# Output projection of an attention layer: first weight unit loaded one stage earlier, first operands made in halves, low halves on VectorE

## The chip, the core and the metric

The kernel runs on one core of a Trainium2 chip. A core has five engines, each with its own instruction queue: TensorE (PE in the rows; its weight loads have rows of their own, PEld), VectorE (DVE), ScalarE (ACT), GpSimd (POOL) and SyncE (SP), which here only issues DMA transfers. They meet through semaphores. On-chip memory is SBUF (128 partitions); TensorE writes its sums to PSUM. The metric is the device time of one execution in microseconds (us); lower is better.

## The reference, cut to what matters

The model is a two-layer decoder over 1024 prompt tokens and 8 x 4 sample tokens, 1056 columns in all. The second layer's attention ends in an output projection, whose result is scaled by a gate and added to the residual:

```python
o = sparse_attend(q, k_sel, v_sel, valid)
return o @ w_o, (k, v, ki)
...
out, (kk, vv, kki) = attn_fn(j, h)
x = x + gt * out
```

Here `o` has 1024 features for each of the 1056 tokens and `w_o` is 1024 x 1024, in 32-bit floats. A dense feed-forward network follows.

## The kernel before

The attention of layer 2 is a row of stages, each a block that all engines leave together: the prompt's attention (`prompt_attention_phase`), the samples' attention (`sample_attention_phase`), and the output projection (`output_projection_phase`). After it come the feed-forward network and a final norm.

**Samples' stage.** Eight samples are worked in four groups of two. Their keys and values come page by page into a ring of four places, which `chunk_places` maps to free memory: to `xT` (the residual, parked in DRAM meanwhile), to pieces of the big buffer `arena`, and to `kvx`. When the third group is through (`o_ready` at 3), SP loads the residual back into `xT` in eight transfers (L1776) and waits for all of them before the stage ends (L1733). In the end VectorE copies the last group's output into `oT` (L1892).

**Output projection.** TensorE multiplies at full precision by splitting each operand into a rounded high half and the low rest: `hhi`, `hlo` of the attention output `oT`, and `whi`, `wlo` of the weights. A product is then three matmuls: high by high, low by high, high by low (L1990, L1991, L1992). The weights come in 4 units of 256 output features (`u`), 1 MB each, in two buffers `raw`. The columns are 3 chunks of 352 (`ch`). A unit has 6 tiles (2 blocks of 128 features by 3 chunks), and a tile is 8 row blocks (`k`) x 3 = 24 matmuls into one PSUM bank.

Who makes what, in program order of each engine:

- SP loads units 0 and 1 as soon as the stage begins, units 2 and 3 when a low half has freed a buffer (L1954).
- ScalarE makes the high halves: `hhi` of chunk 0 (L1960), then `whi` of unit 0 (L1966), `hhi` of chunk 1, `whi` of unit 1, `hhi` of chunk 2, `whi` of units 2 and 3.
- GpSimd makes all four `wlo` (L1974), `raw` minus `whi`.
- VectorE makes the three `hlo` (L2000), `oT` minus `hhi`, and then adds each finished tile to the residual (L80 to L86).
- TensorE waits for a whole `wlo` before a unit, and in unit 0 for the `hlo` of each chunk before that chunk's first tile.

**Prompt's attention and its buffer.** The stage keeps attention weights of several pairs of heads at once in `arena`, in slots that `units(h)` gives out and `probs` turns into addresses; `before(h)` works out from overlapping slots which earlier pair must be read out first. One fifth of the pairs have the slots from 24 on.

Of the kernel before, what the change touches and what calls it, by code (L numbers as in the profile page):

```python
# [14 lines left out]
ACT = mybir.ActivationFunctionType  # L15
# [1458 lines left out]
def prompt_attention_phase(nc, c, d):  # L1474
# [6 lines left out]
    with ExitStack() as ctx:  # L1481
# [246 lines left out]
def sample_attention_phase(nc, c, d):  # L1728
# [4 lines left out]
    with ExitStack() as ctx:  # L1733
# [5 lines left out]
        qb = c.arena[:, 36 * QU:37 * QU].rearrange("p (r b n) -> p r b n", r=2, b=NB)  # L1739
# [194 lines left out]
def output_projection_phase(nc, c, d):  # L1934

    NU = 4
    with ExitStack() as ctx:
# [18 lines left out]
        @block.scalar
        def _(act):
            def output_hi(ch):
                col = slice(ch * CH, (ch + 1) * CH)
                act.activation(hhi[:, :, col], c.oT[:, :, col], ACT.Copy).then_inc(o_hi, 1)  # L1960
            output_hi(0)
            for u in range(NU):
                act.wait_ge(raw_ready[u % 2], 16 * (u // 2 + 1))
                if u >= 2:
                    act.wait_ge(ready, 6 * (u - 1))
                act.activation(whi[:, u % 2, :], raw[:, u % 2, :], ACT.Copy).then_inc(w_hi, 1)  # L1966
                if u + 1 < NCH:
                    output_hi(u + 1)

        @block.gpsimd  # L1970
        def _(pool):
            for u in range(NU):
                pool.wait_ge(w_hi, u + 1)
                pool.tensor_tensor(wlo[:, u % 2, :], raw[:, u % 2, :], whi[:, u % 2, :].bitcast(F32), ALU.subtract).then_inc(w_lo, 1)  # L1974

        @block.tensor
        def _(pe):
            for u in range(NU):
                pe.wait_ge(w_lo, u + 1)
                hi = whi[:, u % 2, :].rearrange("p (k m) -> p k m", k=KD)  # L1980
                lo = wlo[:, u % 2, :].rearrange("p (k m) -> p k m", k=KD)
                for q in range(6):
                    m, ch = divmod(q, NCH)
                    if u:
                        pe.wait_ge(added, 6 * u + q - 5)
                    elif m == 0:
                        pe.wait_ge(o_lo, ch + 1)
                    col, w = slice(ch * CH, (ch + 1) * CH), slice(m * P, (m + 1) * P)
                    for k in range(KD):
                        pe.matmul(c.ps[:, q, 0:CH], hi[:, k, w], hhi[:, k, col], start=(k == 0), stop=False)  # L1990
                        pe.matmul(c.ps[:, q, 0:CH], lo[:, k, w], hhi[:, k, col], start=False, stop=False)  # L1991
# [113 lines left out]
def build(nc, d):  # L2105
    with ExitStack() as ctx:
# [38 lines left out]
        with ExitStack() as actx:  # L2145
# [6 lines left out]
            c.small_ready = c.new_sem("sa_small_ready")  # L2152
            c.kvx = None
            with ExitStack() as pctx:
# [115 lines left out]
```

## Time and profile before

| | us |
|---|---|
| median of 3 runs | 2565.94 (2565.53 to 2567.43) |
| profiled execution, its time | 2571.24 |
| profiled execution, its span | 2569.6 |
| TensorE busy in the span | 2393.0 (93%) |
| output projection: first instruction to last matmul's start | 1647.29 to 1753.1 |

The profile is one execution, so sums are made against 2571.24 us and then carried over to the median. In the rows, times are us from the span's start. A row of the timeline is: start, duration, engine, line of the kernel, operation, what is written <- what is read, shapes, count, and in brackets how long the engine was idle before it and what released it. A row of the waits is: engine and what it was to make, <- what it waited for, total us, number of times, longest. A row of the stretches gives the stretch, its length, the busy time (and number of instructions) of PE, PEld, DVE, ACT and POOL, then the granted TensorE clock as a share of 2.4 GHz, the busy share of the DMA engines and GB/s. The durations of matmuls overlap, so their pace is read from start to start.

### The profile page before, as it was taken

To read this page: it belongs to the slowest core of one execution; us is meant where nothing else is said; L and a number is where in the kernel's file an instruction comes from. 1 tells how busy PE (TensorE), PEld (TensorE's weight loads), DVE (VectorE), ACT (ScalarE), POOL (GpSimd) and SP (SyncE) were. 2 spreads that over 40 slices of the span, in tenths; PEclk is the share of its full clock that TensorE was granted. 3 is DMA by queue.
4 is the path that set the end of the run, shared out by engine and by line. 5 is a ranking of instruction groups with operands and counts; after the bars stand their busy time and mean duration, and the time that the engine had idled before them with its cause. 6 is when DMAs were issued, how large, how long until landed. Compare 5 with 4: busy or idle time off the path is not lost. (4 is left out here: it accounts for less than half of the span.)

```text
span 2569.6 us, 39663 instructions
## 1 busy us (share of the span) xinstructions
PE 2393.0 (93%) x14980; PEld 2061.4 (80%) x14980; DVE 1151.9 (45%) x2605; ACT 670.6 (26%) x1193; POOL 573.5 (22%) x404
## 2 busy tenths in 40 slices
PE   4889999999999998989969996698999999999997
PEld 3679999999999965366624443497999999999995
DVE  6664333333333352668835662415533333333336
ACT  2151111111111042567346671204211111111102
POOL 2203122211222005100045652210222112221111
PEclk8999999999999999989989998899999999999998
DMA  9712111011111034063130048501210111111101
GB/s 403 285 68 82 50 49 46 22 46 49 49 49 49 0 126 121 9 222 108 37 92 13 20 129 271 210 1 50 83 41 25 49 49 49 49 49 49 49 0 68
DMA packets 69172, 206.60 MB, mean 80 GB/s; under 512 B 9588, under 2 KB 31636, under 8 KB 56532
## 3 DMA queue, kind: packets, MB, share of 16 engines
q1 hardware_dynamic: 58992, 185.20, 20.1%
q0 software_dynamic: 6080, 15.19, 1.8%
q10 hardware_dynamic: 4004, 4.96, 0.6%
q8 instruction: 57, 0.93, 0.1%
q14 instruction: 39, 0.32, 0.0%
HBM read 188.52 MB, written 16.13 MB: 80 GB/s over the span
## 5 line engine op out<-in xcount | busy, mean ns | idle before, releaser
L748 PE MATMUL ps<-f_hhi,f_whi 128*128 128x352 f32 x2112 | 682.6, 323 | 3.6 <-DVE f_hlo L295 3.6
L749 PE MATMUL ps<-f_hhi,f_wlo 128*128 128x352 f32 x2112 | 676.8, 320 | 0.0
L750 PE MATMUL ps<-f_hlo,f_whi 128*128 128x352 f32 x2112 | 676.5, 320 | 0.0
L718 POOL TENSOR_TENSOR f_wlo<-f_raw,f_whi 128x2048 fp32r<-128x2048 f32 x62 | 285.2, 4602 | 1224.4 <-ACT f_whi L677 1040.8
L80 DVE SCALAR_TENSOR_TENSOR xT<-ps,mod,xT 128x352 f32<-128x352 f32 (+1 forms) x552 | 314.1, 572 | 206.5 <-PE ps L770 121.4
L748 PEld LDWEIGHTS ps<-f_hhi,f_whi 128*128 128x128 f32 x2112 | 396.0, 188 | 7.6 <-DVE f_hlo L295 6.5
L749 PEld LDWEIGHTS ps<-f_hhi,f_wlo 128*128 128x128 f32 x2112 | 397.0, 188 | 0.0
L750 PEld LDWEIGHTS ps<-f_hlo,f_whi 128*128 128x128 f32 x2112 | 395.7, 187 | 0.0
L768 PE MATMUL ps<-f_ahi,f_whi 128*128 128x352 f32 x1056 | 340.6, 323 | 0.0
L769 PE MATMUL ps<-f_ahi,f_wlo 128*128 128x352 f32 x1056 | 338.3, 320 | 0.0
L770 PE MATMUL ps<-f_alo,f_whi 128*128 128x352 f32 x1056 | 338.0, 320 | 0.0
L677 ACT ACTIVATE f_whi<-f_raw 128x2048 fp32r<-128x2048 f32 x66 | 126.2, 1915 | 543.1 <-PE ps L770 414.8
L783 DVE TENSOR_TENSOR f1n_g<-f1n_sq,ps 128x352 f32<-128x352 f32 x66 | 34.4, 521 | 383.1 <-PE ps L750 382.4
L783 DVE TENSOR_TENSOR f0n_g<-f0n_sq,ps 128x352 f32<-128x352 f32 x66 | 34.4, 521 | 383.2 <-PE ps L750 382.4
L769 PEld LDWEIGHTS ps<-f_ahi,f_wlo 128*128 128x128 f32 x1056 | 198.4, 188 | 0.0
L768 PEld LDWEIGHTS ps<-f_ahi,f_whi 128*128 128x128 f32 x1056 | 198.0, 188 | 0.0
L770 PEld LDWEIGHTS ps<-f_alo,f_whi 128*128 128x128 f32 x1056 | 197.9, 187 | 0.0
L1686 POOL TENSOR_TENSOR arena<-arena,pa_rl 128x1024 f32<-128x1024 f32 (+7 forms) x128 | 144.0, 1146 | 162.8 <-DVE pa_rl L1671 162.7
L1091 PE MATMUL ps<-oT,ai_w 128*128 128x352 f32 x480 | 149.3, 468 | 1.2 <-ACT ai_rel L1248 1.2
L1661 DVE CUSTOM_DVE_ANT_0 arena<-ps,mb 128x1024 f32<-128x1024 f32 (+7 forms) x128 | 91.9, 755 | 86.8 <-PE ps L1596 86.3
L1091 PEld LDWEIGHTS ps<-oT,ai_w 128*128 128x128 f32 x480 | 90.4, 192 | 49.5 <-issue 4.2
L684 ACT ACTIVATE f1n_sq<-ps 128x352 f32<-128x352 f32 x66 | 30.6, 465 | 340.1 <-PE ps L750 340.1
(317 smaller groups left out, 2839.8 us busy)
## 6 DMA issues: line engine op xcount, KB each, us to landing
f_raw<-in_ffn SPq DMA_DIRECT2D x66, 1024.0 KB, 4.8
ada_raw<-in_ada SPq DMA_DIRECT2D x18, 2048.0 KB, 12.3
arena<-in_ckv SPq DMA_DIRECT2D x56, 256.0 KB, 3.2
xT<-in_ada SPq DMA_DIRECT2D x12, 1024.0 KB, 5.7
ai_w<-in_win SPq DMA_DIRECT2D x6, 1024.0 KB, 7.3
xT<-in_ckv SPq DMA_DIRECT2D x24, 256.0 KB, 2.7
xT<-in_xT SPq DMA_DIRECT2D x8, 528.0 KB, 7.7
x<-xT SPq DMA_DIRECT2D x8, 528.0 KB, 13.8
```

The source lines that it names most:

```text
L80: ins = dve.scalar_tensor_tensor(out=x, in0=psum[:, 0:n], scalar=gate[:, 0:1], in1=x, op0=ALU.mult, op1=ALU.add)
L677: act.activation(whi[:, a, :], raw[:, a % 2, :], ACT.Copy).then_inc(w_hi, 1)
L718: pool.tensor_tensor(wlo[:, a, :], raw[:, a % 2, :], whi[:, a, :].bitcast(F32), ALU.subtract).then_inc(w_lo, 1)
L748: pe.matmul(c.ps[:, bank, 0:CH], hi[:, k, side, :], hhi[:, k, col], start=(k == 0), stop=False)
L749: pe.matmul(c.ps[:, bank, 0:CH], lo[:, k, side, :], hhi[:, k, col], start=False, stop=False)
L750: last = pe.matmul(c.ps[:, bank, 0:CH], hi[:, k, side, :], hlo[:, k, col], start=False, stop=(k == KD - 1))
L768: pe.matmul(c.ps[:, q % 6, 0:CH], hi[:, k, w], ahi[:, k, col], start=(k == 0), stop=False)
L769: pe.matmul(c.ps[:, q % 6, 0:CH], lo[:, k, w], ahi[:, k, col], start=False, stop=False)
L770: last = pe.matmul(c.ps[:, q % 6, 0:CH], hi[:, k, w], alo[:, k, col], start=False, stop=(k == 1))
L1091: ins = pe.matmul(c.ps[:, n % 4, 0:CH], wt[:, k, job[1] * P:(job[1] + 1) * P], h[:, k, cols(job[2])], start=(k == 0), stop=(k == KD - 1))
L1661: dve.tensor_tensor_reduce(out=probs(i, 2 * sp + a, 0, L), in0=src, in1=c.mb[:, MB0[q]:MB0[q] + L], scale=-SCALE, scalar=-NEG, op0=ALU.add ...
L1686: pool.tensor_tensor(p, p, rl[:, s // 2 % 4, r:r + 1].to_broadcast([P, (pairs[i][0] + 1) * P]), ALU.mult).then_inc(p_ready, 1)
```

## The change

Three things change in the output projection, and one in how memory is given out.

1. The first weight unit is loaded in the samples' stage, ahead of the eight loads of the residual, into a buffer `up3` that lives from the prompt's stage to the end of the projection. It then serves as one of the two weight buffers.
2. `whi` of unit 0 and `hhi` of chunk 0 are made in two halves of row blocks (k 0 to 3, k 4 to 7) in turn, likewise their low halves; in the first tile TensorE waits before k = 0 and again before k = 4.
3. GpSimd has no work in the stage; VectorE makes `wlo` as well. Those of units 2 and 3 stand between its residual additions.
4. To make room, `arena` is 4 slots shorter. Pairs with h % 5 == 3 and more than 4 blocks keep half of their weights in `up3`, and a quarter of the ring's second place is there too.

```diff
@@ prompt_attention_phase
         def units(h):
+            n = pairs[h // 2][0] + 1
+            if h < 24 and h % 5 == 3 and n > 4:
+                return set(range(24, 32))
             base = 8 * (h % 5) if h < 24 else (32, 34, 36, 24, 26)[(h - 24) % 5]
-            return set(range(base, base + pairs[h // 2][0] + 1))
+            return set(range(base, base + n))
...
         def probs(i, g8, k0, w):
-            at = min(units(2 * i + g8 // G)) * QU + (pairs[i][0] + 1) * P * (g8 % G) + k0
+            h, g, n = 2 * i + g8 // G, g8 % G, (pairs[i][0] + 1) * P
+            if h < 24 and h % 5 == 3 and n > 4 * P:
+                at = n * (g % 2) + k0
+                return c.up3[:, at:at + w] if g >= 2 else pr[:, 24 * QU + at:24 * QU + at + w]
+            base = min(units(h))
+            at = (base if base < 28 else base - 4) * QU + n * g + k0
             return pr[:, at:at + w]
@@ chunk_places
-            [at(4), at(12), at(20), at(28)],
+            [at(4), at(12), at(20), c.up3[:].rearrange("p (k n) -> p k n", k=4)],
             [at(0), at(8), at(16), at(24)],
-            [at(32)] + [c.kvx[:, 4 * u:4 * u + 4, :] for u in range(3)] if c.kvx is not None else None]
+            [at(28)] + [c.kvx[:, 4 * u:4 * u + 4, :] for u in range(3)] if c.kvx is not None else None]
@@ sample_attention_phase
             sp.wait_ge(o_ready, KVR // 2 + 1)
+            sp.dma_start(c.up3[:, :], d.wo[0]).then_inc(c.wo_ready[0], 16)
             for j in range(KD):
                 sp.dma_start(c.xT[:, j, :], d.x[j]).then_inc(x_back, 16)
@@ output_projection_phase
-        raw = sb("raw", [P, 2, UNIT])
+        raw1 = sb("raw1", [P, UNIT])
+        raw = [c.up3[:, :], raw1[:, :]]
...
-            for u in range(NU):
+            for u in range(1, NU):
                 if u >= 2:
-                    sp.wait_ge(w_lo, u - 1)
-                sp.dma_start(raw[:, u % 2, :], d.wo[u]).then_inc(raw_ready[u % 2], 16)
+                    sp.wait_ge(w_lo, u)
+                sp.dma_start(raw[u % 2], d.wo[u]).then_inc(raw_ready[u % 2], 16)
...
-            output_hi(0)
-            for u in range(NU):
-                act.wait_ge(raw_ready[u % 2], 16 * (u // 2 + 1))
-                if u >= 2:
-                    act.wait_ge(ready, 6 * (u - 1))
-                act.activation(whi[:, u % 2, :], raw[:, u % 2, :], ACT.Copy).then_inc(w_hi, 1)
-                if u + 1 < NCH:
-                    output_hi(u + 1)
-
-        @block.gpsimd
-        def _(pool):
-            for u in range(NU):
-                pool.wait_ge(w_hi, u + 1)
-                pool.tensor_tensor(wlo[:, u % 2, :], raw[:, u % 2, :], whi[:, u % 2, :].bitcast(F32), ALU.subtract).then_inc(w_lo, 1)
...
+            act.wait_ge(raw_ready[0], 16)
+            weight_hi(0, slice(0, HU))
+            output_hi(0, LOW)
+            weight_hi(0, slice(HU, UNIT))
+            output_hi(0, HIGH)
+            output_hi(1, FULL)
+            act.wait_ge(raw_ready[1], 16)
+            weight_hi(1, slice(0, UNIT))
+            output_hi(2, FULL)
+            for u in range(2, NU):
+                act.wait_ge(raw_ready[u % 2], 32)
+                act.wait_ge(ready, 6 * (u - 1))
+                weight_hi(u, slice(0, UNIT))
...
-                pe.wait_ge(w_lo, u + 1)
+                if u:
+                    pe.wait_ge(w_lo, u + 2)
...
-                    elif m == 0:
-                        pe.wait_ge(o_lo, ch + 1)
+                    elif m == 0 and ch:
+                        pe.wait_ge(o_lo, ch + 2)
...
+                        if u == 0 and q == 0 and k % HK == 0:
+                            pe.wait_ge(w_lo, k // HK + 1)
+                            pe.wait_ge(o_lo, k // HK + 1)
...
+            weight_lo(1, 0, slice(0, HU))
+            output_lo(1, 0, LOW)
+            weight_lo(2, 0, slice(HU, UNIT))
+            output_lo(2, 0, HIGH)
+            output_lo(3, 1, FULL)
+            output_lo(4, 2, FULL)
+            weight_lo(3, 1, slice(0, UNIT))
             for n in range(6 * NU):
+                if n % 6 == 0 and 0 < n < 6 * (NU - 1):
+                    weight_lo(n // 6 + 3, n // 6 + 1, slice(0, UNIT))
                 dve.wait_ge(ready, n + 1)
@@ build
+                c.up3 = actx.enter_context(nc.sbuf_tensor("up3", [P, UNIT], F32))
-                c.arena = kctx.enter_context(nc.sbuf_tensor("arena", [P, 39 * QU], F32))
+                c.arena = kctx.enter_context(nc.sbuf_tensor("arena", [P, 35 * QU], F32))
```

On ScalarE, at the start of the output projection, this stood in a row before (each row: line, operation, written <- read, shape, count):

```order
L1960 ACTIVATE wo_hhi<-oT 128x8x352
L1966 ACTIVATE wo_whi<-wo_raw 128x2048
L1960 ACTIVATE wo_hhi<-oT 128x8x352
L1966 ACTIVATE wo_whi<-wo_raw 128x2048
L1960 ACTIVATE wo_hhi<-oT 128x8x352
L1966 ACTIVATE wo_whi<-wo_raw 128x2048 x2
```

And this stands on ScalarE there now (`up` is the buffer `up3`):

```order
L1975 ACTIVATE wo_whi<-up 128x1024
L1972 ACTIVATE wo_hhi<-oT 128x4x352
L1975 ACTIVATE wo_whi<-up 128x1024
L1972 ACTIVATE wo_hhi<-oT 128x4x352
L1972 ACTIVATE wo_hhi<-oT 128x8x352
L1975 ACTIVATE wo_whi<-wo_raw 128x2048
L1972 ACTIVATE wo_hhi<-oT 128x8x352
L1975 ACTIVATE wo_whi<-up 128x2048
L1975 ACTIVATE wo_whi<-wo_raw 128x2048
```

The weights' first high half moved to the front, the first two operands come in halves, and chunk 1 is made ahead of unit 1's weights.

On VectorE, from the samples' last copy to the first residual additions, there stood before:

```order
L1892 COPY oT<-ps 64x2x8 x8
L1733 UNCONDITIONAL_BRANCH
L1995 UNCONDITIONAL_BRANCH
L2000 TENSOR_TENSOR wo_hlo<-oT,wo_hhi 128x8x352 x3
L80 SCALAR_TENSOR_TENSOR xT<-ps,mod,xT 128x352 x2
```

And now:

```order
L1901 COPY oT<-ps 64x2x8 x8
L1741 UNCONDITIONAL_BRANCH
L2014 UNCONDITIONAL_BRANCH
L2023 TENSOR_TENSOR wo_wlo<-up,wo_whi 128x1024
L2019 TENSOR_TENSOR wo_hlo<-oT,wo_hhi 128x4x352
L2023 TENSOR_TENSOR wo_wlo<-up,wo_whi 128x1024
L2019 TENSOR_TENSOR wo_hlo<-oT,wo_hhi 128x4x352
L2019 TENSOR_TENSOR wo_hlo<-oT,wo_hhi 128x8x352 x2
L2023 TENSOR_TENSOR wo_wlo<-wo_raw,wo_whi 128x2048
L80 SCALAR_TENSOR_TENSOR xT<-ps,mod,xT 128x352 x2
```

Three subtractions became seven, and unit 1's low half stands ahead of the first residual addition.

On SP, at the end of the samples' stage and the start of the projection, there stood before:

```order
L1776 DMA xT<-x 128x1056 x8
L1733 UNCONDITIONAL_BRANCH
L1949 UNCONDITIONAL_BRANCH
L1954 DMA wo_raw<-in_wo 128x2048 x4
```

And now:

```order
L1783 DMA up<-in_wo 128x2048
L1785 DMA xT<-x 128x1056 x8
L1741 UNCONDITIONAL_BRANCH
L1961 UNCONDITIONAL_BRANCH
L1966 DMA wo_raw<-in_wo 128x2048
L1966 DMA up<-in_wo 128x2048
L1966 DMA wo_raw<-in_wo 128x2048
```

One of the four weight loads moved ahead of the residual's eight.

## Rows read from the trace of the kernel before

**Rows 1.** The page, busy time of each engine, share of the span, instructions.

```profile
PE 2393.0 (93%) x14980; PEld 2061.4 (80%) x14980; DVE 1151.9 (45%) x2605; ACT 670.6 (26%) x1193; POOL 573.5 (22%) x404
```

**Rows 2.** The waits, 1640 to 1775 us, those that end at the projection's start.

```profile
PE ps L1990 <- POOL wo_wlo L1974: 13.5, 1, 13.5
PE ps L1990 <- DVE wo_hlo L2000: 0.6, 1, 0.6
```

**Rows 3.** The timeline of ScalarE, 1646 to 1662 us.

```profile
1647.31 2.55 ACT L1960 ACTIVATE wo_hhi<-oT 128x2816 fp32r<-128x2816 f32 x1 [9.26 <-PEq L1733]
1652.08 1.91 ACT L1966 ACTIVATE wo_whi<-wo_raw 128x2048 fp32r<-128x2048 f32 x1 [2.22 <-DMA wo_raw<-in_wo]
1653.90 2.53 ACT L1960 ACTIVATE wo_hhi<-oT 128x2816 fp32r<-128x2816 f32 x1
1656.34 1.89 ACT L1966 ACTIVATE wo_whi<-wo_raw 128x2048 fp32r<-128x2048 f32 x1
1658.14 2.54 ACT L1960 ACTIVATE wo_hhi<-oT 128x2816 fp32r<-128x2816 f32 x1
```

**Rows 4.** The timeline of VectorE, 1645 to 1680 us, without the residual additions.

```profile
1645.19 1.59 DVE L1892 COPY oT<-ps 64x16 f32<-64x16 f32 x8 [0.53 <-PE ps L1837]
...
1649.89 3.09 DVE L2000 TENSOR_TENSOR wo_hlo<-oT,wo_hhi 128x2816 fp32r<-128x2816 f32 x1 [3.11 <-ACT wo_hhi L1960]
1656.46 5.08 DVE L2000 TENSOR_TENSOR wo_hlo<-oT,wo_hhi 128x2816 fp32r<-128x2816 f32 x1 [3.48 <-ACT wo_hhi L1960]
...
1661.46 7.47 DVE L2000 TENSOR_TENSOR wo_hlo<-oT,wo_hhi 128x2816 fp32r<-128x2816 f32 x1
```

**Rows 5.** The timeline of GpSimd, 1640 to 1720 us.

```profile
1654.08 4.51 POOL L1974 TENSOR_TENSOR wo_wlo<-wo_raw,wo_whi 128x2048 fp32r<-128x2048 f32 x1 [35.10 <-ACT wo_whi L1966]
...
1658.55 7.42 POOL L1974 TENSOR_TENSOR wo_wlo<-wo_raw,wo_whi 128x2048 fp32r<-128x2048 f32 x1
1686.81 4.60 POOL L1974 TENSOR_TENSOR wo_wlo<-wo_raw,wo_whi 128x2048 fp32r<-128x2048 f32 x1 [20.83 <-ACT wo_whi L1966]
```

**Rows 6.** The timeline of TensorE's matmuls, 1658 to 1670 us.

```profile
1658.64 0.66 PE L1990 MATMUL ps<-wo_hhi,wo_whi 128*128 128x352 f32 x1 [13.49 <-POOL wo_wlo L1974]
...
1668.04 0.32 PE L1992 MATMUL ps<-wo_hlo,wo_whi 128*128 128x352 f32 x1
1668.98 0.43 PE L1990 MATMUL ps<-wo_hhi,wo_whi 128*128 128x352 f32 x1 [0.63 <-DVE wo_hlo L2000]
```

**Rows 7.** Stretches from the samples' end to the projection's end.

```profile
1645.20:1649.00 3.80, 0.00 (x0) 0.00 (x0) 1.36 (x8) 1.69 (x1) 0.00 (x0) 0.99 0.16 26
1649.00:1658.60 9.60, 0.00 (x0) 0.00 (x0) 5.23 (x2) 7.38 (x5) 4.53 (x2) 0.50 0.50 208
1658.60:1662.40 3.80, 3.75 (x13) 3.76 (x14) 3.80 (x2) 2.08 (x1) 3.80 (x1) 0.50 0.72 244
...
1668.90:1753.30 84.40, 84.31 (x528) 84.15 (x528) 15.26 (x38) 3.83 (x2) 9.21 (x2) 1.00 0.02 7
```

**Rows 8.** SP's timeline, 1620 to 1647 us: the loads of the residual.

```profile
1623.15 3.80 SPq L1776 DMA_DIRECT2D xT<-x  x8
```

**Rows 9.** SP's own waits, 1610 to 1646 us, the last one of the stage.

```profile
SPq L1733 <- DMA xT<-x: 8.9, 1, 8.9
```

**Rows 10.** Stretches of the samples' last group.

```profile
1627.00:1632.00 5.00, 0.67 (x13) 0.40 (x11) 3.96 (x12) 1.86 (x1) 0.00 (x0) 0.99 1.02 416
1632.00:1636.00 4.00, 3.50 (x19) 2.63 (x21) 0.97 (x2) 1.04 (x5) 0.00 (x0) 0.59 0.82 333
1636.00:1640.00 4.00, 4.00 (x34) 2.37 (x32) 0.08 (x1) 0.60 (x1) 0.00 (x0) 1.00 0.00 0
```

**Rows 11.** The tile of the raw weights: its four DMA transfers, issue to landing.

```profile
DMA to landing us min/median/max: 4.7/4.8/6.8
```

**Rows 12.** ScalarE's timeline, 1755 to 1770 us: ten narrower instructions in a run.

```profile
1755.98 4.90 ACT L247 ACTIVATE f1n_sq<-xT 128x352 f32<-128x352 f32 x10 [46.34 <-PEq L2118]
```

**Rows 13.** Line L802: VectorE's weight subtractions in the feed-forward network, min/median/max ns.

```profile
L802 DVE TENSOR_TENSOR f_wlo<-f_raw,f_whi x4: 2291/2291/2292, 154.8 to 1781.3; 128x2048 fp32r<-128x2048 f32 x4
```

More of the change, by code:

```diff
@@ L1738, in sample_attention_phase @@
         qbd, kn = c.qbd, c.kn
-        qb = c.arena[:, 36 * QU:37 * QU].rearrange("p (r b n) -> p r b n", r=2, b=NB)
+        qb = c.arena[:, 32 * QU:33 * QU].rearrange("p (r b n) -> p r b n", r=2, b=NB)
         vn = c.mb[0:NT, 0:2 * NB * 2 * P].bitcast(F32).rearrange("p (b n) -> p b n", b=NB)
@@ L1936, in output_projection_phase @@
     NU = 4
+    HK, HU = KD // 2, UNIT // 2
     with ExitStack() as ctx:
@@ L1947, in output_projection_phase, with output_hi, weight_hi @@
         block = ctx.enter_context(nc.Block())
+        FULL, LOW, HIGH = slice(0, KD), slice(0, HK), slice(HK, KD)
         @block.sync
         def _(sp):
-            for u in range(NU):
+            for u in range(1, NU):
                 if u >= 2:
-                    sp.wait_ge(w_lo, u - 1)
-                sp.dma_start(raw[:, u % 2, :], d.wo[u]).then_inc(raw_ready[u % 2], 16)
+                    sp.wait_ge(w_lo, u)
+                sp.dma_start(raw[u % 2], d.wo[u]).then_inc(raw_ready[u % 2], 16)
         @block.scalar
         def _(act):
-            def output_hi(ch):
+            def output_hi(ch, ks):
                 col = slice(ch * CH, (ch + 1) * CH)
-                act.activation(hhi[:, :, col], c.oT[:, :, col], ACT.Copy).then_inc(o_hi, 1)
-            output_hi(0)
-            for u in range(NU):
-                act.wait_ge(raw_ready[u % 2], 16 * (u // 2 + 1))
-                if u >= 2:
-                    act.wait_ge(ready, 6 * (u - 1))
-                act.activation(whi[:, u % 2, :], raw[:, u % 2, :], ACT.Copy).then_inc(w_hi, 1)
-                if u + 1 < NCH:
-                    output_hi(u + 1)
-        @block.gpsimd
-        def _(pool):
-            for u in range(NU):
-                pool.wait_ge(w_hi, u + 1)
-                pool.tensor_tensor(wlo[:, u % 2, :], raw[:, u % 2, :], whi[:, u % 2, :].bitcast(F32), ALU.subtract).then_inc(w_lo, 1)
+                act.activation(hhi[:, ks, col], c.oT[:, ks, col], ACT.Copy).then_inc(o_hi, 1)
+            def weight_hi(u, part):
+                act.activation(whi[:, u % 2, part], raw[u % 2][:, part], ACT.Copy).then_inc(w_hi, 1)
+            act.wait_ge(raw_ready[0], 16)
[11 more added lines that the diff above has]
+                weight_hi(u, slice(0, UNIT))
         @block.tensor
@@ L1996, in _, with output_lo, weight_lo @@
         def _(dve):
-            for ch in range(NCH):
+            def output_lo(n, ch, ks):
                 col = slice(ch * CH, (ch + 1) * CH)
-                dve.wait_ge(o_hi, ch + 1)
-                dve.tensor_tensor(hlo[:, :, col], c.oT[:, :, col], hhi[:, :, col].bitcast(F32), ALU.subtract).then_inc(o_lo, 1)
+                dve.wait_ge(o_hi, n)
+                dve.tensor_tensor(hlo[:, ks, col], c.oT[:, ks, col], hhi[:, ks, col].bitcast(F32), ALU.subtract).then_inc(o_lo, 1)
+            def weight_lo(n, u, part):
+                dve.wait_ge(w_hi, n)
+                dve.tensor_tensor(wlo[:, u % 2, part], raw[u % 2][:, part], whi[:, u % 2, part].bitcast(F32), ALU.subtract).then_inc(w_lo, 1)
+            weight_lo(1, 0, slice(0, HU))
[5 more added lines that the diff above has]
+            weight_lo(3, 1, slice(0, UNIT))
             for n in range(6 * NU):
+                if n % 6 == 0 and 0 < n < 6 * (NU - 1):
+                    weight_lo(n // 6 + 3, n // 6 + 1, slice(0, UNIT))
                 dve.wait_ge(ready, n + 1)
@@ L2152, in build @@
             c.small_ready = c.new_sem("sa_small_ready")
+            c.wo_ready = [c.new_sem("wo_raw_ready0"), c.new_sem("wo_raw_ready1")]
             c.kvx = None
```

4 lines of the change are left out of this document (2 added, 2 removed).

## The prediction, made before the changed kernel ran

> **What bounds the kernel now.** I read the page first: TensorE is busy for 93% of the span [rows 1], so a change outside its work can only win where TensorE stands still. The waits around the output projection name that place: one wait of 13.5 us, put down to GpSimd's first `wlo`, and a second, shorter one put down to VectorE's `hlo` [rows 2]. The timelines show how the first arises. ScalarE enters the stage at 1647.31 and rounds chunk 0, then waits 2.22 us for the weights, which land 4.8 us after their issue [rows 3, 11]. Rounding unit 0 takes 1.91 us [rows 3], GpSimd's subtraction another 4.51 us [rows 5], and TensorE starts at 1658.64 [rows 6]. I call 1647.31 t0 from here on; TensorE starts at t0 + 11.33.
>
> The second wait hides a larger fact. The three `hlo` have one shape and take 3.09, 5.08 and 7.47 us [rows 4]; GpSimd's second `wlo` takes 7.42 us where others take 4.51 and 4.60 [rows 5]. Lay the starts and ends side by side: `hlo` 1 starts at 1656.46, GpSimd's first subtraction ends at 1658.59, and 1658.59 + 3.0 = 1661.5 is where `hlo` 1 ends. GpSimd's second starts at 1658.55, and 1661.5 + 4.5 = 1666.0 is where it ends. `hlo` 2 starts at 1661.46, and 1666.0 + 3.0 = 1669.0 is where it ends, within 0.1 us. So these two kinds of instruction do not overlap at all: each waits until the other is done. VectorE's chain ends with GpSimd's inside it, and the third tile (first of chunk 2) starts only at 1668.98 = t0 + 21.67 [rows 6]. From there on TensorE runs 528 matmuls in 84.40 us without a stop, 0.160 us each [rows 7]. So the quantity to forecast is the start of the third tile against t0; all behind it is the same work.
>
> **What the change does to that, part by part.**
>
> *Early load.* Unit 0 is now asked for at the same point as the residual, at 1623.15 [rows 8], 24 us ahead of t0. It takes bandwidth from the eight loads of the residual behind it: 1 MB at the 416 GB/s of that stretch is 2.5 us [rows 10]. SP waits 8.9 us for those loads, to about 1635.9 [rows 8, 9], and in 1636 to 1640 no transfer runs [rows 10]. They would land at about 1638.4. The stage ends with VectorE's copies at 1645.19 + 1.59 = 1646.78 [rows 4], so the delay is hidden by 8 us of attention work; without that cover it would cost the 2.5 us. Nothing else waits behind SP there. Unit 1 is issued at t0 and lands some 4.8 us later (6.8 at worst) [rows 11]; ScalarE gets to it at t0 + 7.1 (below), so it is hidden too. Net cost 0.
>
> *ScalarE.* From start to start a chunk takes 2.44 us and a unit 1.82 [rows 3]. The trace has no halves of them. A straight line through the 352-wide rows, 0.49 each [rows 12], and the unit's 1.82 gives 1.02 us for half a unit (1024) and 1.32 for half a chunk (1408). By width alone they would be 0.91 and 1.22, in all 0.4 us less for the four; if each also held up the next for the 0.1 us by which a duration exceeds the pace [rows 3], 0.4 more. I take the line. The order is half unit, half chunk, half unit, half chunk, chunk 1, unit 1, chunk 2. Starts after t0: 0, 1.02, 2.34, 3.36, 4.68, 7.12, 8.94; `hhi` of chunk 2 ends at 8.94 + 2.54 = 11.48.
>
> *VectorE.* Alone, 2048 elements take 2.29 us [rows 13] and 2816 take 3.09 [rows 4], about 1.04 ns an element and 0.16 fixed: half a unit 1.23, half a chunk 1.63. With GpSimd idle there is nobody to wait for. `wlo` first half 1.13 to 2.36; `hlo` low half, once ScalarE's is there at 2.42, 2.45 to 4.08; `wlo` second half to 5.3; `hlo` second half to 6.9; `hlo` 1 waits for ScalarE (7.22), 7.25 to 10.34; `hlo` 2 waits for ScalarE (11.48), 11.51 to 14.60; unit 1's `wlo` to 16.9. Unit 1 is needed only after six tiles, some 30 us after t0, so that is covered by 13 us. The first residual additions are queued behind it, but TensorE asks for the first of them only in unit 1.
>
> *TensorE.* Start at t0 + 4.13. The clock has fallen to half of 2.4 GHz by then as it has now: it fell at about 1649, 3.8 us after the last matmul [rows 7], and the new start lies at 1651.4. After the present start, 13 matmuls take 3.80 us at 1.2 GHz [rows 7]; I let the same happen. First tile: 3.80 + 11 x 0.16 = 5.56, to 9.7. Its second half finds its operands (6.9) ready. Second tile: waits for `hlo` 1 (10.34), runs 10.4 to 14.2 (24 x 0.16 = 3.84). Third tile: waits for `hlo` 2 (14.60), starts at 14.65. The difference is 21.67 - 14.65 = **7.0 us**.
>
> *Units 2 and 3.* VectorE now makes their `wlo`, 2.29 us each, between residual additions. It may hold up the first addition of a unit: ScalarE's 1.9 us behind the unit's last tile, then 2.3, make 4.2 us against a tile's 3.84. Half a microsecond late, once a unit, while TensorE asks for that sum six tiles later: 0.
>
> *Prompt's stage.* The slots move, their overlaps do not: with the new `units`, `before` gives the same number for each of the 32 values of h, so no wait is added. The same instructions read and write other addresses of the same length. I put 0 there.
>
> One page of the Trainium skill speaks against cutting the first operands up. The trace shows 0.49 us for 352 elements against 1.82 for 2048 [rows 3, 12], so a piece costs little beside its width. "VectorE: DVE Perf Modes" (section on the TRN2 errata) says that a ScalarE instruction from SBUF pays a fixed 224 cycles each time, so that many small tiles pay it often. By its formula, as an estimate, the chain on ScalarE would end at t0 + 11.75 and the gain be 6.7 us; the measured pace of 2.44 us for a chunk lies under its 2.53.
>
> **Rivals.**
>
> *A: the clock comes late.* Nothing in the trace ties the rise to the 13th matmul. If the whole first tile runs at 1.2 GHz (24 x 0.292 = 7.0 us), it ends at 11.1, the third starts at 15.0 and the gain is 6.7. If the second does too, the third starts at 18.2 and the gain is 3.5, within the noise. For: the start now has short pauses behind it (0.7 and 0.4 us). Against: 3.80 us were enough at the present start, and after the pause in 1627 to 1632 the clock was back at full by 1636 [rows 7, 10]. "TensorE: Matmul & The Clock Gate" (Part 1) holds that the number of slow matmuls varies from run to run of one kernel; this trace is one run, and the rows can't show it.
>
> *B: slower.* The same mechanism going on: TensorE, started early on operands that come in pieces, stays at 1.2 GHz. Each tile at that clock costs 7.0 - 3.84 = 3.2 us. With three slow tiles the gain is 0.3, with five it is a loss of 6. It decides from the fourth slow tile on, that is if the clock stays low beyond 21 us of nearly unbroken work, against 3.80 seen.
>
> *C: VectorE is not freed.* If what stretched `hlo` to 5.08 and 7.47 us were TensorE's or ScalarE's reading and not GpSimd, they would be as long now: `hlo` 1 to 12.3, `hlo` 2 to 19.8, gain 1.9 us, no visible change. Against it stands that the sums of starts and ends above come out within 0.1 us.
>
> *D: the early load does not help* because the stage ends later: the residual's loads would have to slip by 8 us more than worked out, at 416 GB/s another 3.4 MB. Each microsecond beyond that is lost one for one; at 7 us nothing is left.
>
> **How the numbers follow.** From the profiled execution: 2571.24 - 7.0 = 2564.2 us. It stands 5.3 us over the median of the runs shown, and the gain is a difference inside the program, so I carry it over: 2565.94 - 7.0 = **2558.9 us**, 0.27% less. What a measurement of this kernel can tell from no change is about 0.2%, 5.1 us. Chances: forecast 0.74, A with one slow tile 0.08 (2559.3), A with two 0.05 (2562.4), B 0.03, C 0.05 (2564.0), D 0.05 (2559 to 2566). Faster by over 0.2%: forecast, first A and a little of D, 0.83; slower 0.03; same 0.14. The range: at best VectorE's `hlo` hold up no tile, then the third starts at 4.13 + 5.56 + 3.84 = 13.5 and the gain is 8.1, to 2557.8; the runs shown spread by 1 to 2 us, which gives 2556.7. Above, the second A is taken in: 2562.4.
>
> **What would show it.** Right: TensorE's first matmul of the stage some 4.1 us after ScalarE's first instruction; all `hlo` of full width at 3.1 us; third tile at 14 to 15 us; no wait of ScalarE for weights; transfers of the samples' last group over before 1640. Wrong: `hlo` still of unlike lengths (C), a granted clock of 0.50 beyond the second tile (A, B), the stage entered later than 0.6 us after VectorE's last copy (D). And if other stages have moved by microseconds, the sum is not the whole story.

## The result, and the profile after

| | before | after |
|---|---|---|
| median, 12 runs each | 2569.01 us (2565.53 to 2574.66) | 2562.23 us (2553.99 to 2570.05) |
| ratio, 95% interval | | 0.9977 (0.9966 to 0.9987) |
| profiled execution / its span | 2571.24 / 2569.6 us | 2565.98 / 2564.4 us |
| mean granted clock | 0.974 | 0.970 |
| ScalarE's first instruction to SP's first load for the network | 108.64 us | 101.20 us |

The kernel became faster by 0.23%, 5.9 us (3.3 to 8.7). The forecast was 2558.9 us, 7.0 us less than the 2565.94 of the three runs shown. Those three are among before's 12 runs, and lie at their lower end: the twelve have a median 3.1 us higher. The last line of the table is the stage itself, from t0 (ScalarE's first instruction of the projection) to the point at which SP asks for the network's first weights: it lost 7.44 us.

The page's first part, against [rows 1]: TensorE's busy time is the same within 4 us, VectorE has six instructions more, GpSimd four fewer and 21 us less.

```profile
PE 2397.0 (93%) x14980; PEld 2061.6 (80%) x14980; DVE 1153.5 (45%) x2611; ACT 670.7 (26%) x1195; POOL 552.9 (22%) x400
```

Four rows of the changed kernel's waits, 1635 to 1770 us (waiting engine and line, what it waited for: total, times, longest), against [rows 2]:

```profile
DVE f1n_rstd L275 <- PE ps L255: 10.9, 2, 10.1
ACT wo_whi L1975 <- PEq L1741: 9.3, 1, 9.3
...
PEld ps L2009 <- issue: 6.5, 1, 6.5
PE ps L2009 <- DVE wo_hlo L2019: 6.4, 2, 6.3
```

The 13.5 us wait for GpSimd is gone. TensorE waits 6.3 us for VectorE's first `hlo`, then 0.1 once more. ScalarE's first rounding waits only for the stage to open, no longer for weights. (The first row belongs to the network; the third is TensorE's same start, seen at its weight loads.)

ScalarE's timeline, 1646 to 1660 us (start, duration, line, what is written and read), against [rows 3]:

```profile
1648.52 1.06 ACT L1975 ACTIVATE wo_whi<-up 128x1024 fp32r<-128x1024 f32 x1 [9.26 <-PEq L1741]
1649.48 1.36 ACT L1972 ACTIVATE wo_hhi<-oT 128x1408 fp32r<-128x1408 f32 x1
1650.75 1.04 ACT L1975 ACTIVATE wo_whi<-up 128x1024 fp32r<-128x1024 f32 x1
1651.69 3.80 ACT L1972 ACTIVATE wo_hhi<-oT 128x1408 fp32r<-128x1408 f32 x2
1655.40 1.89 ACT L1975 ACTIVATE wo_whi<-wo_raw 128x2048 fp32r<-128x2048 f32 x1
1657.20 2.56 ACT L1972 ACTIVATE wo_hhi<-oT 128x2816 fp32r<-128x2816 f32 x1
```

t0 is 1648.52. The halves follow one another at 0.96 and 1.27 us, where the line through the older rows gave 1.02 and 1.32; `hhi` of chunk 2 ends at t0 + 11.24 (forecast 11.48).

VectorE's timeline, 1645 to 1668 us, without the residual additions, against [rows 4]:

```profile
1646.39 1.59 DVE L1901 COPY oT<-ps 64x16 f32<-64x16 f32 x8 [0.53 <-PE ps L1846]
1649.61 1.22 DVE L2023 TENSOR_TENSOR wo_wlo<-up,wo_whi 128x1024 fp32r<-128x1024 f32 x1 [1.62 <-ACT wo_whi L1975]
1650.87 1.62 DVE L2019 TENSOR_TENSOR wo_hlo<-oT,wo_hhi 128x1408 fp32r<-128x1408 f32 x1
1652.41 1.22 DVE L2023 TENSOR_TENSOR wo_wlo<-up,wo_whi 128x1024 fp32r<-128x1024 f32 x1
1653.55 1.62 DVE L2019 TENSOR_TENSOR wo_hlo<-oT,wo_hhi 128x1408 fp32r<-128x1408 f32 x1
1655.53 3.09 DVE L2019 TENSOR_TENSOR wo_hlo<-oT,wo_hhi 128x2816 fp32r<-128x2816 f32 x1 [0.36 <-ACT wo_hhi L1972]
1659.79 3.09 DVE L2019 TENSOR_TENSOR wo_hlo<-oT,wo_hhi 128x2816 fp32r<-128x2816 f32 x1 [1.17 <-ACT wo_hhi L1972]
1662.80 2.29 DVE L2023 TENSOR_TENSOR wo_wlo<-wo_raw,wo_whi 128x2048 fp32r<-128x2048 f32 x1
```

Both whole `hlo` take 3.09 us, where [rows 4] has 3.09, 5.08 and 7.47. VectorE now waits for ScalarE at both (0.36 and 1.17 us), so the chain that sets the third tile runs over ScalarE.

TensorE's first matmul of each of the first three tiles, from its timeline, against [rows 6]:

```profile
1652.64 0.63 PE L2009 MATMUL ps<-wo_hhi,wo_whi 128*128 128x352 f32 x1 [6.29 <-DVE wo_hlo L2019]
...
1658.68 0.43 PE L2009 MATMUL ps<-wo_hhi,wo_whi 128*128 128x352 f32 x1
...
1662.94 0.43 PE L2009 MATMUL ps<-wo_hhi,wo_whi 128*128 128x352 f32 x1 [0.15 <-DVE wo_hlo L2019]
```

They start at t0 + 4.12, + 10.16 and + 14.42 (forecast 4.13, 10.4 and 14.65; before, the first and third at 11.33 and 21.67).

Stretches of the stage (PE, PEld, DVE, ACT, POOL busy with instructions; granted clock, DMA share, GB/s), against [rows 7]:

```profile
1646.40:1650.10 3.70, 0.00 (x0) 0.00 (x0) 1.86 (x9) 1.58 (x2) 0.00 (x0) 1.00 0.24 38
1650.10:1652.60 2.50, 0.00 (x0) 0.00 (x0) 2.46 (x3) 2.50 (x3) 0.00 (x0) 0.53 0.87 364
1652.60:1657.00 4.40, 4.36 (x15) 4.39 (x16) 4.04 (x3) 4.40 (x3) 0.00 (x0) 0.50 0.51 169
1657.00:1662.90 5.90, 5.78 (x35) 5.29 (x33) 4.73 (x3) 2.76 (x2) 0.00 (x0) 0.99 0.13 54
1662.90:1747.20 84.30, 84.26 (x528) 83.97 (x528) 21.81 (x40) 3.83 (x2) 0.00 (x0) 1.00 0.04 13
```

The clock falls before the first matmul, 15 matmuls run at 1.2 GHz, and the rest of the stage at 2.4: the same 528 matmuls in 84.30 us, against 84.40.

SP's own wait at the end of the samples' stage, against [rows 9]:

```profile
SPq L1741 <- DMA xT<-x: 11.8, 1, 11.8
```

It began when the eight issues ended, at 1628.88, so the residual had landed at 1640.7. From the first issue (1624.28) that is 16.4 us; before it was 12.7 and the forecast 15.2. The stage ends with VectorE's copies at 1647.98, so 7.3 us of cover are left.

**Where the profiled time went.** The two spans differ by 5.2 us, the stage by 7.4, so other stages moved as well, both ways. SP's loads of the network's weights mark the last stages; between the third and the fourth lie 40.05 us in both traces, which the table leaves out:

| stretch | before | after | difference |
|---|---|---|---|
| start to the prompt's stage | 1291.57 | 1288.99 | -2.58 |
| prompt's stage, first query load to the samples' first | 131.5 | 135.3 | +3.8 |
| from there to t0 | 224.23 | 224.19 | -0.04 |
| projection, t0 to the network's first load | 108.64 | 101.20 | -7.44 |
| network's entry, SP's first to third load | 16.83 | 19.67 | +2.84 |
| network, SP's fourth load to the output's first store | 735.64 | 733.88 | -1.76 |
| rest | 21.13 | 21.08 | -0.05 |

The two that grew are looked at first. Stretches of the prompt's stage, before and after (same columns):

```profile
1310.00:1320.00 10.00, 4.99 (x18) 1.83 (x16) 4.91 (x10) 4.77 (x8) 7.27 (x5) 0.84 0.60 169
1320.00:1330.00 10.00, 5.14 (x16) 1.68 (x16) 4.91 (x10) 4.77 (x8) 7.15 (x5) 0.84 0.05 16
```

```profile
1307.40:1317.40 10.00, 4.99 (x12) 1.72 (x12) 4.91 (x10) 4.22 (x7) 5.61 (x4) 0.50 0.62 169
1317.40:1327.40 10.00, 6.64 (x16) 1.92 (x12) 3.35 (x6) 2.94 (x6) 6.91 (x4) 0.57 0.05 15
```

And of the network's entry, first before, then after:

```profile
1753.40:1756.50 3.10, 0.02 (x1) 0.00 (x0) 0.84 (x3) 0.52 (x2) 0.00 (x0) 1.00 0.00 0
1756.50:1759.00 2.50, 2.47 (x8) 1.63 (x9) 0.00 (x0) 2.40 (x6) 0.00 (x0) 1.00 0.84 256
```

```profile
1747.20:1750.30 3.10, 0.00 (x0) 0.00 (x1) 0.84 (x3) 0.55 (x2) 0.00 (x0) 0.83 0.00 0
1750.30:1753.00 2.70, 2.70 (x5) 1.70 (x6) 0.00 (x0) 1.60 (x4) 0.00 (x0) 0.50 0.74 258
```

In both places the granted clock is lower after: 0.50 and 0.57 against 0.84, and 0.50 against 1.00, behind the same pause of 3.1 us. Whether the change does that or chance does, the experiments had to say.

### The profile page after: what moved, and what is told of

It is laid out like the page before. It is cut to its first block and busy times, and to the rows that moved or that the text cites. A ratio compares the mean times of both kernels' runs of the same rounds, so it can differ in the third digit from the quotient of the medians.

```text
span 2564.4 us, 39668 instructions
## 1 busy us (share of the span) xinstructions
PE 2397.0 (93%) x14980; PEld 2061.6 (80%) x14980; DVE 1153.5 (45%) x2611; ACT 670.7 (26%) x1195; POOL 552.9 (22%) x400
## 5 line engine op out<-in xcount | busy, mean ns | idle before, releaser
L1694 POOL TENSOR_TENSOR arena<-arena,pa_rl 128x896 f32<-128x896 f32 (+7 forms) x122 | 134.9, 1127 | 161.3 <-DVE pa_rl L1679 161.2
L1669 DVE CUSTOM_DVE_ANT_0 arena<-ps,mb 128x896 f32<-128x896 f32 (+7 forms) x122 | 86.1, 743 | 87.8 <-PE ps L1604 87.3
L684 ACT ACTIVATE f0n_sq<-ps 128x352 f32<-128x352 f32 x66 | 30.6, 465 | 340.1 <-PE ps L750 340.1
```

Source lines behind the costliest of these rows:

```text
L1669: dve.tensor_tensor_reduce(out=probs(i, 2 * sp + a, 0, L), in0=src, in1=c.mb[:, MB0[q]:MB0[q] + L], scale=-SCALE, scalar=-NEG, op0=ALU.add ...
L1694: pool.tensor_tensor(p, p, rl[:, s // 2 % 4, r:r + 1].to_broadcast([P, (pairs[i][0] + 1) * P]), ALU.mult).then_inc(p_ready, 1)
```

## Experiments

Theory: the stage gains 7.4 us by three parts (early load, halves, VectorE's lows), and the lower clock elsewhere comes and goes without the change. Rivals: the moved slots slow the prompt's stage; GpSimd was not what stretched `hlo`; one of the parts is worth nothing. "Stage" is t0 to the network's first load; in the traces of before it is 108.6, after 101.2. The ratio is against before, with its 95% interval, from 10 to 12 runs of most kernels and 5, 6 and 9 of three.

**The changed kernel again** (no edit).

> The changed kernel once more. Theory (the gain is the earlier third tile; what the trace of after lost elsewhere, 3.8 us in the prompt's stage and 2.8 us at the start of the feed-forward network, is the granted clock and differs from run to run): the third tile again 14.4 us after the stage's first ScalarE instruction, while the prompt's stage from its ninth query load back to its first (135.3 us in after, 131.5 in before) and the feed-forward network's entry up to its first weight reload (19.7 us in after, 16.8 in before) may take other lengths than in the trace of after. Rival (the change causes both losses): 135.3 and 19.7 us again, within 0.5 us.

Median 2563.05, ratio 0.9968 (0.9956 to 0.998). TensorE starts at t0 + 4.13 and runs 20 slow matmuls, five more than in the first trace, so that the third tile follows the second without a wait; the stage takes 101.33 all the same. So the stage repeats within 0.15 us. The prompt's stage does not: 132.2 now, with the slots where they were at 135.3. Nor does the network's entry: 18.52.

**The slots alone**: `up3` and the new `units` and arena, but before's projection and no early load.

```
+ raw = [c.up3[:, :], raw1[:, :]]
- sp.dma_start(c.up3[:, :], d.wo[0])        # in the samples' stage
  (projection as before)
```

> Only the new slots of the prompt's stage and the shorter arena; no early load, and the projection as before (with the new buffer as one of its two raw buffers). Theory: slots cost nothing; third tile 21.7 us after the stage's first ScalarE instruction as before, the prompt's stage 131 to 136 us as the clock falls, ratio to before 1.000 within 0.001. Rival (the slots cost): the prompt's stage 135 us and ratio 1.0015.

Ratio 1.0002 (0.999 to 1.0014), stage 108.38, third tile at t0 + 21.63, prompt's stage 131.25, against before's 131.5. The slots cost nothing.

**Before again**, one trace, to see its own scatter (no edit).

> The kernel before once more, one trace. Theory: the projection again at 11.3 and 21.7 us, 108.5 us to the network's first load, within 0.3 us; all other stages may differ from the trace of before by 2 to 4 us with the granted clock, the network's entry among them (56.9 in before). Rival (before holds its clock at the entry because of how its projection ends): 56.9 us again.

2570.97 us, stage 108.55, third tile at 21.8; but prompt's stage 134.5 and the network's entry 19.67, where the first trace of before had 131.5 and 16.83. Before's own two traces differ in these stages by as much as before and after did. The table's +3.8 and +2.84 are not the change's.

**Without the early load.**

```
- sp.dma_start(c.up3[:, :], d.wo[0]).then_inc(c.wo_ready[0], 16)
- for u in range(1, NU):
+ for u in range(NU):
```

> The change without the early load: SP asks for unit 0 when the projection begins, all else as in after. Theory: everything on ScalarE waits for the weights to land, 4.8 us, so TensorE starts at 8.9 and the third tile at 19.2 us after the stage begins (after: 4.1 and 14.4); the early load is worth 4.8 us of the 7.2. Rival (the halves and VectorE do the work, the load is only a matter of order): third tile at 15 to 16.

Ratio 0.9983 (0.9972 to 0.9995). ScalarE's timeline shows where it lies:

```profile
1649.49 1.06 ACT L1974 ACTIVATE wo_whi<-up 128x1024 fp32r<-128x1024 f32 x1 [14.00 <-DMA up<-in_wo]
```

The load is issued at 1644.75 and lands 4.7 us later; ScalarE, which now asks for weights first, waits for it. VectorE's last copy ended at 1644.23, so the stage opens 5.26 us behind it, against 0.54 in the changed kernel (1648.52 behind 1647.98). From ScalarE's first instruction on all is as in the changed kernel (4.13, 14.41, 101.14). The expectation counts from the point at which the stage opens in the changed kernel; from there, 4.72 us earlier, TensorE starts at 8.85 and the third tile at 19.13 (expected 8.9 and 19.2). The early load is worth the 4.7 us between. It is not a gain on top of before, where ScalarE rounded chunk 0 while the weights came: it is what makes it possible to begin with the weights.

**Weights' lows back on GpSimd**, all else as changed.

```
+ @block.gpsimd
+ def _(pool):
+     weight_lo(1, 0, slice(0, HU)); weight_lo(2, 0, slice(HU, UNIT))
+     for u in range(1, NU): weight_lo(u + 2, u, slice(0, UNIT))
- (the same calls on VectorE)
```

> The change, but with all low halves of the weights made by GpSimd as before, in the same halves and order. Theory (VectorE's and GpSimd's subtractions exclude each other for a whole instruction): VectorE's first low half waits for GpSimd's first, TensorE starts at 5.0, the three instructions of VectorE and GpSimd behind it queue up singly, the second tile starts near 12 and the third near 19.5 us after the stage begins; the full-width subtractions show lengths of 3.1 plus whole waits (up to 7.5 us), GpSimd's of 4.5 plus whole waits. Rival (what stretched them was TensorE's or ScalarE's reading): VectorE's stay as long as in after, 3.1 us each, third tile at 14.4 to 15.

Ratio 0.9999 (0.9988 to 1.001), stage 107.34. From GpSimd's timeline, VectorE's last `hlo`, and TensorE's first matmul of each of the first three tiles:

```profile
1650.94 7.30 POOL L1995 TENSOR_TENSOR wo_wlo<-wo_raw,wo_whi 128x2048 fp32r<-128x2048 f32 x1 [1.64 <-ACT wo_whi L1975]
1680.29 4.61 POOL L1995 TENSOR_TENSOR wo_wlo<-up,wo_whi 128x2048 fp32r<-128x2048 f32 x1 [22.05 <-ACT wo_whi L1975]
```

```profile
1653.70 7.49 DVE L2030 TENSOR_TENSOR wo_hlo<-oT,wo_hhi 128x2816 fp32r<-128x2816 f32 x1
```

```profile
1647.19 0.63 PE L2020 MATMUL ps<-wo_hhi,wo_whi 128*128 128x352 f32 x1 [7.28 <-DVE wo_hlo L2030]
1653.83 0.43 PE L2020 MATMUL ps<-wo_hhi,wo_whi 128*128 128x352 f32 x1 [0.75 <-DVE wo_hlo L2030]
1661.24 0.66 PE L2020 MATMUL ps<-wo_hhi,wo_whi 128*128 128x352 f32 x1 [3.33 <-DVE wo_hlo L2030]
```

The same subtraction takes 7.30 us on GpSimd while VectorE has one, and 4.61 while it has none. VectorE's last `hlo` takes 7.49. Laid side by side: GpSimd's began at 1650.94, could go only when VectorE's third `hlo` was over (1653.7), and 1653.7 + 4.5 = 1658.2 is its end; 1658.2 + 3.0 = 1661.2 is the end of VectorE's. The exclusion is of whole instructions, and it is between these two engines. The Trainium skill, "SBUF — State Buffer", says that a VectorE instruction with two SBUF inputs contends with a GpSimd instruction that reads SBUF (section "Who interferes with whom"), and that the second to issue blocks until the first finishes (section "Summary: rules for kernel authors"). This trace, with its 7.30 and 7.49 us, and [rows 4, 5] agree.

The three tiles start at t0 + 5.11, 11.75 and 19.16 (expected 5.0, 12 and 19.5). Behind the wait of 3.33 us the third tile has ten matmuls at half pace again, with a granted clock of 0.50 from 1661.5 to 1664.0: from its start to the network's first load it takes 88.18 us, against 86.78 in the changed kernel. So some 1.4 of the 6.1 us by which this stage is longer than the changed kernel's (101.20) are the clock's.

**No halves**: first unit and chunk whole, all else as changed.

```
- weight_hi(0, slice(0, HU)); output_hi(0, LOW)
- weight_hi(0, slice(HU, UNIT)); output_hi(0, HIGH)
+ weight_hi(0, slice(0, UNIT)); output_hi(0, FULL)
  (VectorE and the waits likewise)
```

> The change with the first unit and chunk 0 made whole (weights first), early load and VectorE's low halves kept. Theory: VectorE's first two subtractions end at 4.2 and 7.5 us, TensorE starts at 7.5 instead of 4.1; `hlo` of chunk 2 is there at 14.2 but two tiles of TensorE now come first, third tile at 16.9 instead of 14.4; from the first ScalarE instruction to SP's first load of the feed-forward network 103.7 us instead of 101.3. Rival (the third tile hangs on `hlo` of chunk 2 alone, so an earlier start of TensorE is worth nothing): third tile at 14.4, 101.3 us.

Ratio 0.9995 (0.9985 to 1.0005). TensorE's first matmul is 3.5 us later against t0 (1646.54), at + 7.62:

```profile
1654.16 0.63 PE L2003 MATMUL ps<-wo_hhi,wo_whi 128*128 128x352 f32 x1 [9.79 <-DVE wo_hlo L2013]
```

The third tile starts at + 17.58 (expected 16.9: 16 matmuls ran slow), and the stage takes 104.22 (expected 103.7), 3.0 us more than in the first trace of the changed kernel (101.20). It is less than 3.5 because the later `hlo` hold up nothing here, while in that trace the second and third tiles still start when an `hlo` ends. The ratio doesn't show all of this: a stage 4.4 us shorter than before's 108.64 would give 0.9983, just outside the interval. What took the rest back is not shown.

**VectorE's lows alone**, in the kernel before: no early load, no halves.

```
- (the GpSimd block of the projection)
+ def weight_lo(u): ...                     # on VectorE
+ if ch == 0: weight_lo(0)                  # behind the first hlo
```

> The kernel before with one edit: VectorE makes the low halves of the weights, unit 0's between the first two `hlo`, unit 1's behind the third. No early load, no halves, old slots. Theory: TensorE starts at 9.1, third tile at 18.4 instead of 21.7; first ScalarE instruction to SP's first load of the feed-forward network 105.3 us instead of 108.5. Rival (moving work to VectorE only pays with the early load): 21 us or more, 108 us.

Ratio 0.9993 (0.9978 to 1.0008); stage 105.54, 3.1 us less than before; TensorE starts at t0 + 9.07 and the third tile at + 18.90 (expected 9.1 and 18.4). VectorE's timeline:

```profile
1652.79 2.29 DVE L1993 TENSOR_TENSOR wo_wlo<-wo_raw,wo_whi 128x2048 fp32r<-128x2048 f32 x1 [1.05 <-ACT wo_whi L1966]
1655.23 3.09 DVE L1998 TENSOR_TENSOR wo_hlo<-oT,wo_hhi 128x2816 fp32r<-128x2816 f32 x1
1659.47 3.09 DVE L1998 TENSOR_TENSOR wo_hlo<-oT,wo_hhi 128x2816 fp32r<-128x2816 f32 x1 [1.15 <-ACT wo_hhi L1960]
```

With GpSimd idle, 5.08 and 7.47 have become 3.09 twice. That settles the rival that VectorE is held up by something else.

**Chunks in the outer loop** (two tiles of chunk 0, then of chunk 1, ...), for more cover of `hlo` 1 and 2; then the same **with 20 matmuls that nobody reads** at the stage's start, to hold the clock.

```
- m, ch = divmod(q, NCH)
+ ch, m = divmod(q, 2)
  (VectorE's residual additions in the same order)
+ for _i in range(20): pe.matmul(c.ps[:, 6, 0:P], c.ones[:, :], c.ident[:, :], ...)   # second kernel only
```

> The changed kernel with only the tiles in the order of chunks. Theory: no tile waits for `hlo` of chunk 1 or 2, the third tile starts at 13.5 instead of 14.4, first ScalarE instruction to the network's first load 100.3 us instead of 101.3; ratio a hair under that of the changed kernel, 0.9965. Rival (the two short pauses were covered): 101.3 us.

> The change and two more edits, to test the clock's part: tiles of a unit in the order of chunks (both blocks of features of chunk 0 first), so that no tile waits for a later `hlo`; and 20 small matmuls without a reader on TensorE at the start of the stage, 4 us or so. Theory: the granted clock stays at 2.4 GHz from the start, the first tile takes 3.8 instead of about 5.6 us, no tile waits after the first; first ScalarE instruction to SP's first load of the feed-forward network 98.6 us instead of 101.3; ratio to before 0.996. Rival (a clock that comes late whatever TensorE does, or small matmuls that hold up the first tile): 100.3 us or more.

The order alone: ratio 0.9973 (0.9962 to 0.9985), from 9 runs; stage 100.48 (expected 100.3), 0.8 us less than 101.3. With the 20 matmuls: 0.9963 (0.995 to 0.9976), stage 99.23 (expected 98.6), clock 1.00 throughout the stage; the first real matmul is at + 4.48 instead of 4.13, since the 20 run over, and the first tile's second half waits 0.2 us for its `hlo`. Another 1.25 us.

**Such matmuls at the network's entry as well** (20 at the projection's start, 5 behind its last tile, 2 at the network's start), and **at the entry alone**, on the changed kernel.

```
+ for _i in range(5): pe.matmul(c.ps[:, 6, 0:P], ...)     # behind the last tile
+ for _i in range(2): pe.matmul(c.ps[:, 0, 0:P], ...)     # start of the network
```

> As the kernel before it, with 5 more small matmuls behind the projection's last tile and 2 at the start of the feed-forward network, where TensorE stands still for 3.1 us. Theory (the 2.8 us lost at the network's entry in after are the granted clock): from SP's first load of the network to its fourth 56.9 us as in before, against 58 to 60 where the clock fell; ratio to before 0.995. Rival (the loss there is no clock's): 58 to 60 us again.

> The changed kernel with only the 5 + 2 small matmuls at the network's entry. Theory (the time lost there is the granted clock): entry of the network 56.9 us as where the clock held, against 58.4 to 59.8 in seven of eight traces so far; stage itself as in after, 101.3 us. Rival (they delay the barrier or the first sums): 101.3 plus 0.5 to 1, entry 58 to 60.

The first: 0.9967 (0.9955 to 0.9979); the entry takes 16.83 (to SP's fourth load, as the expectations count it, 56.90), but the stage 101.50, not 99.2. Two of its stretches show why:

```profile
1645.20:1646.20 1.00, 0.00 (x0) 0.00 (x0) 0.45 (x3) 0.00 (x0) 0.00 (x0) 0.50 0.00 0
1646.20:1649.20 3.00, 2.94 (x14) 2.97 (x15) 1.83 (x2) 2.96 (x3) 0.00 (x0) 0.50 0.64 202
```

Here the clock was down before the 20 matmuls began at 1646.27; they ran at 1.2 GHz past the point where the operands were ready, and the first real one began at t0 + 7.18. The second: 0.9965 (0.9952 to 0.9979), from 5 runs; stage 101.15, entry 16.83 (56.90 to the fourth load). SP's loads at the entry (first and third), there and in the changed kernel:

```profile
1740.64 0.33 SPq L654 DMA_DIRECT2D f_raw<-in_ffn  x1
...
1757.47 0.33 SPq L657 DMA_DIRECT2D f_raw<-in_ffn  x1
```

```profile
1749.72 0.33 SPq L654 DMA_DIRECT2D f_raw<-in_ffn  x1
...
1769.39 0.33 SPq L657 DMA_DIRECT2D f_raw<-in_ffn  x1
```

**In two pieces**: 8 behind the samples' last transposes, 9 at the projection's start, 5 and 2 at the entry, tiles by chunk.

> Tiles by chunk as in the two runs before, with the small matmuls placed otherwise: 8 behind the samples' last transposes, 9 at the start of the projection, 5 behind its last tile, 2 at the network's entry. Theory: the 20 in one block began when the clock could have fallen already and then ran at half of it and held up the first tile (7.2 instead of 4.1 us); 8 of them directly behind the last work leave no pause, and 9 end 2 us after the stage begins at full clock, 4 at half. First tile's first matmul at 4.1, first ScalarE instruction to the network's first load 98.7 us, entry of the network 56.9 us; ratio to before 0.995. Rival (the clock falls all the same): first tile at its 5.6 us, 100.3 us, entry 58 to 60.

Ratio 0.9964 (0.995 to 0.9978), from 6 runs; entry 16.82, first matmul at + 4.12, but stage 100.02 where 98.7 was forecast. The clock fell behind the pieces, inside the first tile:

```profile
1648.80:1650.80 2.00, 1.93 (x9) 1.96 (x10) 2.00 (x2) 2.00 (x2) 0.00 (x0) 0.77 0.01 4
1650.80:1652.80 2.00, 2.00 (x8) 1.92 (x8) 1.64 (x2) 2.00 (x2) 0.00 (x0) 0.50 0.90 291
```

At the network's entry the clock held through the pause and fell later (0.68 in 1758 to 1761): to SP's fourth load it is 57.75, not the 56.9 expected.

No version clearly beats the changed kernel: the intervals of all of these contain 0.9968, which the repetition of the change gave.

## Why the prediction was right, and where it was wrong

**What bounds the kernel, and the exclusion**: right. Moved back to GpSimd, the subtractions stretch again (7.30 and 7.49 us); away from it, all `hlo` are 3.09. Rival C falls.

**Early load**: no cost, as said, but the residual landed 16.4 us after the first issue, 1.2 us later than worked out; the cover left is 7.3 us, not 8. Rival D falls. Its worth, 4.7 us, was shown by taking it out.

**ScalarE**: the halves were put too high by 0.06 and 0.05 us each; by width alone (0.91 and 1.22) they would have been too low by as much. The fixed cost of a piece shows, and is smaller than the line gave. `hhi` 2 ended at + 11.24; the estimate by "VectorE: DVE Perf Modes" of the Trainium skill (section on the TRN2 errata), 11.75, was further off than the forecast's 11.48.

**VectorE**: durations right (1.22, 1.62, 3.09, 2.29).

**TensorE**: start right to 0.01 us. Slow matmuls: 15, not 13, so the first tile ended at + 10.1, not 9.7. It cost nothing, since `hlo` 2 (+ 14.36) still decides the third tile: + 14.42, forecast 14.65. The third tile's start moved by 7.25 us and the stage gained 7.44, against 7.0. Rival A with one slow tile came close in the repetition, with 20 slow matmuls of 24, and cost 0.13 us of stage; a clock that stays low beyond the first tile (A with two, B) occurred in no trace of the changed kernel. The Trainium skill, "TensorE: Matmul & The Clock Gate" (Part 1), holds that the count of slow matmuls varies from run to run; 15 and 20 in two traces of the changed kernel agree.

**Units 2 and 3, slots**: 0, as said; the slots alone gave 1.0002.

**How the numbers follow**: this step failed. It put the level at "2565.94", the median of three runs, and the spread at "the runs shown spread by 1 to 2 us". In the sum 2565.94 - 7.0 the first term was mis-sized: twelve runs of before have a median of 2569.01 and a spread of 9 us, three later sets of 14 to 35 runs have medians of 2569.28 to 2569.99, and the profiled execution, 2571.24, which the prediction called 5.3 us above the median, lay well inside it. The same gain of 7.0 from 2569.01 gives 2562.0, against 2562.23 measured; the level explains 3.1 of the 3.3 us by which 2558.9 missed. The spread was taken off the range's lower end and not put on the upper one; that end, made from the clock's rival and not from the level, lies 0.2 us above the 12-run median and 0.7 below the ratio times 2569.01, which is 2563.1. The sum from the profiled execution, 2564.2, would have come closer, 2.0 us above the median; but that is one execution, and one can lie anywhere in a spread of 9 us, so coming closer would have been luck. The gain is borne out: 7.0, and the stage's 7.44, lie within the measured 5.9 us (3.3 to 8.7).

What scatters is partly seen: without matmuls that nobody reads at the entry, one trace of eleven (the first of before) has 16.83 there and ten have 18.31 to 19.74; the three traces with such matmuls have 16.82 to 16.83. The trace that the prediction rested on was a lucky one at this entry, though its whole time lies above the median. The prompt's stage ran from 131.25 to 135.5 over all fourteen traces: its mean granted clock was 0.91 or 0.92 in the eight of at most 132.2 us and 0.86 in the four of 135.3 or more. So in both places the time follows the granted clock. What decides in which runs it falls, and why the network's main loop has two lengths (733.9 to 734.4 and 735.6 to 736.5 us), stays open.

**How the parts add up** (stage, single traces): VectorE's lows alone in the kernel before 3.1 us; taken out of the full change (101.20), the halves are worth 3.0, the lows 6.1 (of which some 1.4 are the clock's in that trace), the early load 4.7. These three sum to 13.8, far more than 7.4: the parts are not independent. Without one of them something else comes late and hides what the others would win. The ratios of the single steps (0.9995, 0.9993, 0.9999) are not told from 1 by 10 runs; here the traces decide, not the times.

## What to carry to other kernels

When instructions of one shape have several durations, lay their starts and ends beside the other engines': if the ends match the sum of both engines' own durations, two engines exclude each other, and giving both jobs to one engine can be faster than sharing them (here VectorE also did the job in 2.29 us where GpSimd took 4.51). Price a change of a few microseconds from the stage's own boundaries in the trace, which repeated here within 0.3 us, and take the level, and the width of the range, from many runs: three runs lay 3 us off.

## What was not expected

- The network's entry costs 16.8 or 18.3 to 19.7 us, by the granted clock after the same pause of 3.1 us; seven matmuls that nobody reads gave 16.8 in three traces of three (in one of them the clock fell later, and SP's fourth load came 0.9 us late), yet the time of the kernel with them alone (0.9965) is not told apart from that without (0.9968 and 0.9977).
- Matmuls that nobody reads can cost as much as they save: the same 20 gave a stage of 99.23 when they began at full clock, and 101.50 when the clock had fallen about 1 us earlier, since they then ran at half speed in front of the real ones.
- Before's two profiled runs have spans of 2569.6 and 2569.1 us, and yet the way to the prompt's stage took 1291.57 and 1287.53, that stage 131.5 and 134.5, and the network's entry 16.83 and 19.67: equal spans do not mean equal stages.
